# Cross attention: keys, then queries, and the V chunk cut into 32 narrow units between its steps

### What is the reference?

```python
def memory_cross_attention(xn, memn, wq, wkv, wo):
    q = (xn @ wq).reshape(b, s, XA_HEADS, XA_DIM)
    k, v = jnp.split((memn @ wkv).reshape(m * 0 + b, m, 2, XA_HEADS, XA_DIM), 2, axis=2)
    k, v = k[:, :, 0], v[:, :, 0]
    sc = jnp.einsum('bqhd,bmhd->bhqm', q, k).astype(jnp.float32) * (XA_DIM ** -0.5)
    p = jax.nn.softmax(sc, axis=-1)
    o = jnp.einsum('bhqm,bmhd->bqhd', p.astype(v.dtype), v).reshape(b, s, XA_HEADS * XA_DIM)
    return (o @ wo).astype(xn.dtype)
...
    h = h + mixed @ w_out[l]
    h = h + memory_cross_attention(rmsnorm(h, g_xattn[l]), rmsnorm(mem, g_mem[l]),
                                   xa_wq[l], xa_wkv[l], xa_wo[l])
```

### Which lines change?

K's chunk stays first, the queries' chunk comes second, and K's heads are turned in its middle. The V chunk has the same weights and the same three products, but it is loaded in four groups of eight k tiles by 256 columns and worked in 32 units of six products, one unit for one k tile and one half of the columns. The units go between the attention's steps, which are written out and no longer a part of the general loop; they take their own semaphores. The output of each pair of heads is turned by itself, into one half of a bank, and the output projection's first chunk starts on the first pair's part. The general loop loses its "xa" branches.

```diff
-        C_MIX, C_OUT, C_KVX, C_QX, C_XO = 17, 31, 35, 37, 38
-        C_FF, C_IN2, C_O2, C_GUD, C_PLE, C_PG = 42, 74, 88, 92, 126, 130
-
-        G_FILL, FILL_KT, FILL_COLS = 45, 8, 256
+        C_MIX, C_OUT, C_KX, C_QX, C_XO = 17, 31, 35, 36, 37
+        C_FF, C_IN2, C_O2, C_GUD, C_PLE, C_PG = 41, 73, 87, 91, 125, 129
+
+        G_FILL, G_XV, FILL_KT, FILL_COLS = 45, 113, 8, 256
...
-            for c in range(2):
-                chunks(ktiles(a["xa_wkv"]), c * COLS, 0)
+            chunks(ktiles(a["xa_wkv"]), 0, 0)
             chunks(ktiles(a["xa_wq"]), 0, 0)
+            for half in range(2):
+                for kt in range(0, KT, FILL_KT):
+                    group(ktiles(a["xa_wkv"]), XW + half * FILL_COLS, kt, FILL_KT, FILL_COLS)
...
+            def unit(u, g0, into, act_hi, act_lo):
+
+                g, kt, k = g0 + u // FILL_KT, u % KT, u % FILL_KT
+                assert g == w.n["group"]
+                if k == 0:
+                    pe.wait_ge(w_lo, g + 1)
+                wc = slice(k * FILL_COLS, (k + 1) * FILL_COLS)
+                for t in range(TT):
+                    o = into[:, t * FILL_COLS:(t + 1) * FILL_COLS]
+                    hi, lo = (x[:, kt, t * P:(t + 1) * P] for x in (act_hi, act_lo))
+                    nc.tensor.matmul(o, hi, whi[:, g % SPLIT, wc], start=kt == 0 and t == 0, stop=False,
+                                     skip_group_check=True)
+                    nc.tensor.matmul(o, hi, wlo[:, g % SPLIT, wc], start=False, stop=False, skip_group_check=True)
+                    last = nc.tensor.matmul(o, lo, whi[:, g % SPLIT, wc], start=False, stop=kt == KT - 1,
+                                            skip_group_check=True)
+                if k == FILL_KT - 1:
+                    last.then_inc(mm_done, 1)
+                    w.n["group"] += 1
...
-            chunk(bhi, blo)
-            chunk(ahi, alo, need=(0,))
-            attend(1, {("xa", "q"): (acc_free[C_QX % 2], C_QX // 2 + 1),
-                       ("xa", "k"): (acc_free[(C_QX - 1) % 2], (C_QX - 1) // 2 + 1)})
-            attended(1)
-            turn(pieces(ox, 0))
-            chunk(bhi, blo, 4, need=(0,))
+
+            def x_heads(src, into):
+
+                for n in range(2 * XH):
+                    last = nc.tensor.transpose(into[:, n * P:(n + 1) * P],
+                                               src[:, n % 2, n // 2 * XD:(n // 2 + 1) * XD], ident)
+                last.then_inc(xa_front, 1)
+
+            def x_scores(pair, into):
+
+                for n in range(2):
+                    hd = 2 * pair + n
+                    for t in range(TT):
+                        last = nc.tensor.matmul(into[:, n * COLS + t * SEQ:n * COLS + (t + 1) * SEQ],
+                                                qTx[:, 0, hd * SEQ + t * P:hd * SEQ + (t + 1) * P],
+                                                kTx[:, 0, hd * SEQ:(hd + 1) * SEQ], start=True, stop=True)
+                last.then_inc(xa_front, 1)
+
+            def x_probs(pair, into):
+
+                pe.wait_ge(xa_exp, pair + 1)
+                for n in range(2):
+                    for b in range(4):
+                        last = nc.tensor.transpose(into[:, n * COLS + b * P:n * COLS + (b + 1) * P],
+                                                   probx[:, pair, n, b * P:(b + 1) * P], ident)
+                last.then_inc(xa_pt, 1)
+
+            def x_values(pair, into):
+
+                pe.wait_ge(xa_pts, pair + 1)
+                pe.wait_ge(xa_ptv, pair + 1)
+                pe.wait_ge(xa_v, pair + 1)
+                for n in range(2):
+                    hd = 2 * pair + n
+                    for t in range(TT):
+                        for tk in range(TT):
+                            b = 2 * t + tk
+                            last = nc.tensor.matmul(into[:, (n * TT + t) * XD:(n * TT + t + 1) * XD],
+                                                    probTx[:, pair, n, b * P:(b + 1) * P],
+                                                    kvx[:, tk, XW + hd * XD:XW + (hd + 1) * XD],
+                                                    start=tk == 0, stop=tk == TT - 1)
+                last.then_inc(xa_pv, 1)
+
+            x_done = [0]
+
+            def x_units(n):
+
+                for u in range(x_done[0], x_done[0] + n):
+                    unit(u, G_XV, acc[1][:, u // KT * COLS:(u // KT + 1) * COLS], bhi, blo)
+                x_done[0] += n
+
+            def k_heads():
+                taken_by(pe, C_KX)
+                x_heads(kvx, tb[0])
+
+            def x_turn_out(pair):
+                turn(pieces(ox, 2 * pair * P, 2), lambda: pe.wait_ge(xa_o, pair + 1),
+                     into=tb[1][:, pair * COLS:(pair + 1) * COLS])
+
+            chunk(ahi, alo, need=(0,), hook={2: k_heads})
+            x_units(4)
+            taken_by(pe, C_QX)
+            x_heads(qx, tb[1])
+            x_units(4)
+            pe.wait_ge(xa_prep, 2)
+            x_scores(0, tb[0])
+            x_units(4)
+            x_scores(1, acc[0])
+            x_probs(0, tb[1])
+            x_units(10)
+            x_probs(1, tb[0])
+            x_values(0, acc[0][:, 0:COLS])
+            x_units(10)
+            x_turn_out(0)
+            x_values(1, acc[0][:, COLS:2 * COLS])
+
+            fresh()
+            pe.wait_ge(turned, w.val("turn"))
+            pe.wait_ge(w_lo, w.val("group", 1))
+            c, slot = w.n["chunk"], w.n["group"] % SPLIT
+            products(c, 0, COLS, bhi, blo, [0], slot, 0, COLS, True, False)
+            x_turn_out(1)
+            products(c, 0, COLS, bhi, blo, [1], slot, COLS, COLS, False, False)
+            pe.wait_ge(turned, w.val("turn"))
+            products(c, 0, COLS, bhi, blo, [2, 3], slot, 2 * COLS, COLS, False, True).then_inc(mm_done, 1)
+            w.n["group"] += 1
+            w.n["chunk"] += 1
...
-            block_of(4, ev=lambda: take(lambda t: kvx[:, t, col(1)], r=R_MEM))
-            block_of(4, ev=lambda: take(lambda t: qx[:, t, :], r=R_XA), early=True)
-            attend(1)
-            turn(bhi, 0)
+
+            def x_heads(n, dst, src, scale):
+                act.wait_ge(xa_front, n)
+                nc.scalar.activation(dst[:, 0, :], src[:, :], ACT.Copy, scale=scale).then_inc(xa_prep, 1)
+
+            def x_exp(pair, s):
+                act.wait_ge(xa_max, pair + 1)
+                for n in range(2):
+                    for t in range(TT):
+                        k = n * TT + t
+                        last = nc.scalar.activation(
+                            probx[:, pair, n, t * SEQ:(t + 1) * SEQ], s[:, n * COLS + t * SEQ:n * COLS + (t + 1) * SEQ],
+                            ACT.Exp, bias=negmax[:, pair, k:k + 1], accum_out=sums[:, pair, k:k + 1])
+                last.then_inc(xa_exp, 1)
+
+            def x_probs(pair, s):
+                act.wait_ge(xa_pt, pair + 1)
+                nc.scalar.activation(probTx[:, pair, 0, :], s[:, 0:COLS], ACT.Copy).then_inc(xa_pts, 1)
+
+            def x_vals(half):
+                act.wait_ge(mm_done, G_XV + 2 * half + 2)
+                for t in range(TT):
+                    o = half * COLS + t * FILL_COLS
+                    last = nc.scalar.activation(
+                        kvx[:, t, XW + half * FILL_COLS:XW + (half + 1) * FILL_COLS],
+                        acc[1][:, o:o + FILL_COLS], ACT.Copy, scale=rstd[:, R_MEM, t:t + 1])
+                last.then_inc(xa_v, 1)
+
+            block_of(4, {3: lambda: x_heads(1, kTx, tb[0], 1.0)},
+                     ev=lambda: take(lambda t: qx[:, t, :], r=R_XA), early=True)
+            x_heads(2, qTx, tb[1], XD ** -0.5)
+            conv(1)
+            x_exp(0, tb[0])
+            x_probs(0, tb[1])
+            x_exp(1, acc[0])
+            x_vals(0)
+            conv(1)
+            x_probs(1, tb[0])
+            conv(1)
+            x_vals(1)
+            turn(bhi, 0, 2, src=tb[1][:, 0:COLS])
+            conv(1)
+            w.n["used"] += 4
+            turn(bhi, 2, 2, src=tb[1][:, COLS:2 * COLS])
...
+            def x_max(pair, s):
+                dve.wait_ge(xa_front, pair + 3)
+                V.tensor_reduce(negmax[:, pair, :], s[:, :].rearrange("p (k n) -> p k n", n=SEQ), AX.X, ALU.max,
+                                negate=True).then_inc(xa_max, 1)
+
+            def x_probs(pair, s):
+                dve.wait_ge(xa_pt, pair + 1)
+                V.tensor_copy(probTx[:, pair, 1, :], s[:, COLS:2 * COLS]).then_inc(xa_ptv, 1)
+
+            def x_out(pair):
+                dve.wait_ge(xa_pv, pair + 1)
+                linked()
+                link(V.reciprocal(rinv[:, 0, :], sums[:, pair, :]))
+                linked()
+                k = rinv[:, 0, :].rearrange("p (n t) -> p n t", t=TT).unsqueeze(3).to_broadcast([P, 2, TT, XD])
+                o = ox[:, :, :].rearrange("p t (h d) -> p h t d", d=XD)[:, 2 * pair:2 * pair + 2]
+                src = acc[0][:, pair * COLS:(pair + 1) * COLS].rearrange("p (n t d) -> p n t d", n=2, t=TT)
```

(69 more changed lines are left out.)

### What did one profiled run look like?

The page is one execution under the profiler, slowest core; times in us unless marked ns, Lnnn a source line. Parts: engine busy times, 40 slices in busy tenths (PEclk is TensorE's granted clock), DMA queues, the critical chain, the costliest instruction groups (busy, mean ns, idle before and its releaser), DMA issues.

```text
span 2863.3 us, 32295 instructions
## 1 busy us (share of the span) xinstructions
PE 2818.5 (98%) x13337; PEld 2348.3 (82%) x13337; DVE 1478.5 (52%) x1186; ACT 1223.3 (43%) x1259; POOL 14.7 (1%) x28
## 2 busy tenths in 40 slices
PE   9999999999989999999999999989999999999999
PEld 7887888888878888888888888878888888888887
DVE  4445654445545445444445557655554445444555
ACT  5336454345544334343344533444443333333443
POOL 0000000000000000000000000000000000000000
PEclk9999999999999999999999999999999999999999
DMA  7735015555546565665655655524555555556554
GB/s 254 215 113 191 30 60 184 195 186 202 188 133 187 187 193 183 193 189 190 191 185 196 205 190 191 190 74 167 189 191 191 191 191 191 191 191 191 187 181 147
DMA packets 254404, 507.88 MB, mean 177 GB/s; under 512 B 8194, under 2 KB 14928, under 8 KB 253392
## 3 DMA queue, kind: packets, MB, share of 16 engines
q1 hardware_dynamic: 252096, 495.61, 53.1%
q0 software_dynamic: 2016, 10.36, 1.1%
q10 hardware_dynamic: 176, 0.23, 0.0%
HBM read 504.08 MB, written 2.10 MB: 177 GB/s over the span
## 4 chain that ended last, share of the span: by engine, by line
PE 83%; DVE 2%; ACT 2%; issue 1%; ACTq 0%; DVEq 0%
PE acc L699 26%; PE acc L701 26%; PE acc L700 26%; PE tb L684 2%; PE tb L1024 1%; ACT whi L1195 1%; PE acc L964 1%; DVE wlo L1572 1%; PE tb L984 0%; PE acc L937 0%; DVE negmax L1812 0%; PE acc L967 0%; DVE gt L2200 0%; ACT junk L1249 0%; PE tb L903 0%
## 5 line engine op out<-in xcount | busy, mean ns | idle before, releaser
L1572 DVE TENSOR_TENSOR wlo<-raw,whi 128x2048 fp32r<-128x2048 f32 (+1 forms) x470 | 1072.2, 2281 | 1248.1 <-ACT whi L1195 1248.0
L1195 ACT ACTIVATE whi<-raw 128x2048 fp32r<-128x2048 f32 (+1 forms) x470 | 896.7, 1908 | 1473.0 <-PE acc L701 1471.6
L699 PE MATMUL acc<-whi,ahi 128*128 128x512 f32 (+1 forms) x2000 | 780.0, 390 | 4.8 <-DVE wlo L1572 1.5
L700 PE MATMUL acc<-wlo,ahi 128*128 128x512 f32 (+1 forms) x2000 | 775.8, 388 | 0.0
L701 PE MATMUL acc<-whi,alo 128*128 128x512 f32 (+1 forms) x2000 | 775.8, 388 | 0.0
L699 PE MATMUL acc<-whi,bhi 128*128 128x512 f32 x1560 | 610.2, 391 | 3.3 <-issue 2.4
L701 PE MATMUL acc<-whi,blo 128*128 128x512 f32 x1560 | 607.9, 390 | 0.0
L700 PE MATMUL acc<-wlo,bhi 128*128 128x512 f32 x1560 | 607.9, 390 | 0.0
L699 PEld LDWEIGHTS acc<-whi,ahi 128*128 128x128 f32 x2000 | 376.4, 188 | 83.3 <-issue 4.1
L701 PEld LDWEIGHTS acc<-whi,alo 128*128 128x128 f32 x2000 | 376.2, 188 | 77.3
L700 PEld LDWEIGHTS acc<-wlo,ahi 128*128 128x128 f32 x2000 | 376.5, 188 | 75.6
(11 more groups left out here) (299 smaller groups left out, 1408.3 us busy)
## 6 DMA issues: line engine op xcount, KB each, us to landing
raw<-in_w_ff SPq DMA_DIRECT2D x128, 1024.0 KB, 5.4
raw<-in_w_in SPq DMA_DIRECT2D x119, 1024.0 KB, 5.1
raw<-in_w_gate SPq DMA_DIRECT2D x44, 1024.0 KB, 5.2
raw<-in_w_up SPq DMA_DIRECT2D x44, 1024.0 KB, 5.2
raw<-in_w_down SPq DMA_DIRECT2D x44, 1024.0 KB, 5.0
raw<-in_w_out SPq DMA_DIRECT2D x16, 1024.0 KB, 5.0
raw<-in_w_o SPq DMA_DIRECT2D x16, 1024.0 KB, 5.0
raw<-in_w_ple_gate SPq DMA_DIRECT2D x16, 1024.0 KB, 5.0
```

Source lines behind the costliest of these rows:

```text
L699: nc.tensor.matmul(o, hi[:, kt, tt], whi[:, slot, wc], start=st, stop=False)
L700: nc.tensor.matmul(o, hi[:, kt, tt], wlo[:, slot, wc], start=False, stop=False)
L1195: nc.scalar.activation(whi[:, g % SPLIT, 0:n_], raw[:, g % RAW, 0:n_], ACT.Copy).then_inc(w_hi, 1)
L1572: V.tensor_tensor(wlo[:, g % SPLIT, 0:n_], raw[:, g % RAW, 0:n_], whi[:, g % SPLIT, 0:n_].bitcast(F32), ALU.subtract).then_inc(w_lo, 1)
```

### What were the times without the change?

| | us |
|---|---|
| median of 3 runs | 2863.46 (2862.78 to 2864.96) |
| the profiled execution, its own time | 2865.06 |
| its span | 2863.3 |
| TensorE busy in it | 2818.5 (98%) |
| VectorE busy | 1478.5 (52%) |
| ScalarE busy | 1223.3 (43%) |

### What happened to the run time?

New time over old: 0.9955, so close to no change.

The changed kernel takes 2852.01 us (median of 5 runs, 2851.12 to 2853.07) against 2863.46 us: 11.45 us less, a ratio of 0.9955 with the interval 0.9942 to 0.9968. The forecast was 2853.1 us.

What follows compares the result with a forecast made beforehand. TensorE was taken to bound the kernel (98% busy), but not in the cross attention. 12.1 idle or slow + 1.7 clock - 2.4 narrow units - 1.0 waits = 10.4 us saved, giving 2853.1 us, between 2850.0 and 2857.0.

Steps and rivals of the forecast that it cites:

- The chain leaves TensorE idle: Cross attention, queries' chunk to output projection: 23.4 us pass, TensorE's own work about 11.3, so about 12.1 idle or slow.
- The clock behind the chain: Stretch behind the cross attention's chain of waits: granted clock of 0.76 over 7 us, some 1.7 us more.
- The narrow form's extra cost: V chunk as 32 narrow units: 24.2 us instead of 21.8, 2.4 us extra, priced from two units at 1.51 us.
- The remaining waits: End of the attention: copy of V's second half before the last values 0.7 us, half turn about 0.3 us.
- The sum: Whole change: 12.1 + 1.7 - 2.4 - 1.0 = 10.4 us saved.
- The other side: Maxima and exponentials delay V's splits: four groups waited for, 16.8 us new idle time, 2870 us; chance of slower 0.03.

### Why was the prediction right, and which of its terms were off?

The main cause: in the kernel before, TensorE waited in the cross attention for a chain of maximum, exponential, copy, scaling and split on the other engines, and ran part of the work behind the waits at the lower clock. The change puts the V chunk's products into those waits and starts the output projection on the first half of the output. With the units run ahead of the steps and the output turned whole, and the rest of the change left in, the stretch from the first product behind K's chunk to the next norm's first turn took 79.68 us, against 79.58 in the kernel before and 68.34 in the changed one; the whole kernel took 2865.69 us against 2863.46 before and 2852.01 after. So these two parts carry the gain of 11.45 us. In that stretch TensorE stood idle for 8.8 us before and for 0.6 us after.

- **The chain leaves TensorE idle: held.** The prediction put 12.1 us of idle or slow time into the 23.4 us between the queries' last product and the output projection's first. In the trace after, the same steps, each measured from its start to the next start, take 10.7 us of TensorE (turns 3 x 0.79 and 0.87, scores 1.54 and 1.73, values 1.71 and 1.78, the two half turns 0.36 each, 10.72 in all), so 23.36 less 10.72, 12.6 us, were to be had. The estimate of the steps' own time, 11.3 us, was 0.6 us high, by the scores (3.8 where 3.27 were needed) and the values (3.72 where 3.49 were).
- **The clock behind the chain, 1.7 us: held, though the clock's whole share was larger.** The output projection's first 24 products took 7.17 us before (828.19 to 835.36) where 5.44 are needed at 0.227 us apiece. But the clock falls inside the chain too, which the prediction left within the 12.1 us: the 16 products of the scores took 5.38 us before, at a granted clock of 0.69, where 3.62 are needed at the upper level (1.73 to the second eight and 1.89 for these). So in the kernel before the rows at the lower clock are 3.5 us too long; this is read, not tested. Tested was the kernel with the units ahead and the output turned whole: with scratch products in its waits the granted clock stayed at 1.00 and the stretch took 75.65 us instead of 79.68. Of the 11.34 us between that kernel and the changed one 4.03 are the clock, 7.31 the waits.
- **The narrow form's extra cost: the term that was off most.** The prediction took two narrow units at 1.51 us, 24.2 us for 32, 2.4 us over the V chunk. They took 23.4 us, 1.6 over: the pair that the price was read from contains one restart behind other work (0.21 us to the second product instead of 0.12), and here up to ten units follow each other, at 0.72 us each.
- **The remaining waits: sized a little low.** Forecast were 0.7 us for the copy of V's second half and 0.3 us for the half turn, 1.0 us in all. In the trace after, the last values start 1.18 us behind the first half turn, which itself takes 0.36, and the output projection's first chunk takes 6.34 us where 5.44 and a half turn of 0.36 are work: 0.82 + 0.54 = 1.36 us.
- **The sum.** 12.6 + 1.7 - 1.6 - 1.4 = 11.3 us by the trace, where the prediction had 12.1 + 1.7 - 2.4 - 1.0 = 10.4. The largest miss, the narrow form's price, and the low estimate of what the chain wasted both lay on the cautious side, and the waits' 0.4 us took a part of that back; the forecast of 2853.1 us came out 1.1 us above the median.
- **The other side, maxima and exponentials that delay the weight splits until TensorE waits for each of V's four groups: it did not happen.** ScalarE and VectorE now alternate between the softmax and the weight splits. The low parts of the V groups were ready in time: the second group's from 785.70 to 787.99, used from 790.56; the fourth group's from 801.96 to 804.25, used from 807.50 (two units behind 805.99). The closest is the output projection's second group, ready at 821.85 and used at 822.56.

The lower clock in the kernel before, by stretch (granted clock third from the end), and the row behind the output projection's first 24 products:

```profile
810.00:815.50 5.50, 5.38 (x16) 4.09 (x16) 1.73 (x4) 2.87 (x8) 0.00 (x0) 0.69 0.63 190
828.20:832.00 3.80, 3.80 (x10) 2.99 (x11) 0.00 (x0) 0.00 (x0) 0.00 (x0) 0.55 0.02 4
```

```profile
835.36 0.39 PE L699 MATMUL acc<-whi,bhi 128*128 128x512 f32 x1
```

The lines of VectorE in the timeline of the changed kernel that show the splits in time:

```profile
785.70 2.29 DVE L1681 TENSOR_TENSOR wlo<-raw,whi 128x2048 fp32r<-128x2048 f32 x1 [4.24 <-ACT whi L1264]
...
801.96 2.29 DVE L1681 TENSOR_TENSOR wlo<-raw,whi 128x2048 fp32r<-128x2048 f32 x1 [4.59 <-ACT whi L1264]
...
819.57 2.28 DVE L1681 TENSOR_TENSOR wlo<-raw,whi 128x2048 fp32r<-128x2048 f32 x1
```

What was not foreseen is how the gain divides. With the units between the steps but the output turned whole, the stretch took 75.19 us, 6.85 more than in the changed kernel; with the halves kept but the units ahead, 75.62 us, 7.28 more. Turning the output in two halves looks like a detail beside 32 interleaved units, and taken away alone it costs nearly as much. Without it three waits follow each other at the end (for the last of V 1.0, for the scaled output 1.05, for the split 2.4 us), where only 0.6 us of the first is left in the changed kernel, and the next chunk's products start 0.43 us apart. The two sum to more than the 11.34 us that both make, as some waits and some of the lower clock come with either.

That the rest of the change weighs 0.1 us is a sum of two things of which only one was measured by itself. The narrow form costs 1.6 us. What gives as much back was not tested; a candidate was read in the trace before, where a weight split of ScalarE stood between the copy of the queries and the copy of K's heads, on the chain of waits.

```profile
805.61 0.68 ACT qx L1228
806.29 1.80 ACT whi L1195
808.09 0.91 ACT kTx L1396
```

The Trainium skill, in "Perfetto Trace Analysis", section "Optimization Strategy", says that regimes with different contended engines may gain by being interleaved. The runs agree: 7.28 us here for the place of the units alone.

### What carries over to other kernels?

A chain of short steps between engines can be filled with products that depend on none of them, cut into small units (0.72 us each here; no other size was tried), and the next stage can be let in by its first half. To price such a chain, count the waits, and beside them the work behind the waits that ran at the lower clock: here 7.3 and 4.0 us, taken on the kernel with the units ahead and the output turned whole. Take the price of the cut form from a long run of it, not from a pair with a restart in it.

### What did the runs show of the hardware?

With the units ahead of the steps and the output turned whole, the granted clock was 1.00 from 807 to 812 us and fell around two waits of 1.56 and 2.51 us, with eight transposes of 1.09 us between them: the transposes behind took 1.97 instead of 1.04 us, and from 812 to 824 us, the 12 us that begin with the first of these transposes, the clock averaged 0.72. After the waits of 1.0, 1.05 and 2.4 us of the kernel with the units between the steps and the output turned whole, the 512-column products started 0.43 us apart instead of 0.23 until 829.62, 5.7 us behind the first of them. With both parts undone and scratch products in the waits, TensorE idle for at most 0.5 us at a time, the granted clock stayed at 1.00.

The Trainium skill, in "TensorE: Matmul & The Clock Gate", Part 1, gives TensorE two levels, 1.2 and 2.4 GHz. The spacings of 0.43 and 0.23 us, a ratio of 1.9, agree.

At the upper level products of 256 columns kept 0.12 us between starts where 512 columns have 0.227: halving the width costs about 6% here (0.72 us a unit, twice that for 12 products, against 6 x 0.227 = 1.36 us), as long as the units follow each other.
